# A hybrid attention encoder block: square sums in banks of their own, and a tail that begins with the gate products

## The chip, the cores and the metric

The kernel runs on one core of one Trainium2 chip, as one launch. The metric is the device time of that launch in microseconds (us). All data is float32.

## What is computed

One encoder layer over 16 learned meta tokens and 1024 real tokens of width 1024:

```
h    = LayerNorm(concat(meta, x))
q, k, v, z, gates, ... = split(h @ w_in)
NA   = neighbourhood attention on a 64-wide grid, 8 heads of 64
GDN  = bidirectional gated DeltaNet, 8 heads of 128:
         q, k, v = silu(conv5(q, k, v));  q, k = q/|q| * 128**-0.5, k/|k|
         per chunk: (I + M) solved for u, w; S = S*g + k^T v_new; o = q S + A v_new
         o = o / rms(o) * norm_w * silu(z), forward and backward scan added
mix  = (sigmoid(gate_na) * (NA @ w_na) + sigmoid(gate_gdn) * (GDN @ w_gdn)) @ w_out
h1   = LayerNorm(ALPHA * h + mix)
out  = LayerNorm(ALPHA * h1 + MoE(h1))       # 4 groups of 8 experts, top 2 of one group
```

|q| and |k| are norms over the 128 channels of a head, for each of the 1040 tokens.

## The kernel before

The engines are programmed one by one. Each runs its own list of instructions in order, and they meet through semaphores that count up (`wait_ge`, `then_inc`). The order on each engine is written out by hand. Loads and stores of the weights are issued by SyncE (SP) on one hardware queue.

**The middle stage (`deltanet`)** is a pipeline over heads. Round i has 24 slots t = 0 to 23, and in it four heads are at work: head i is projected and convolved (a), head i-1 has its triangular system inverted (b), head i-2 is scanned over its 8 chunks, three slots to a chunk (c), head i-3 is gated and stored (f). a holds for rounds 0 to 7, b for 1 to 8, c for 2 to 9, f for 3 to 10. For head i in round i:

- TensorE (PE) projects keys in slots 0 to 5, queries in 6 to 11, values in 12 to 17. Each third of the 1040 columns (347, 347, 346) is a *piece* and takes two slots, half of the contraction in each (L1032). A float32 matmul shows in the profile as two passes.
- ScalarE (ACT) copies each piece to SBUF (`fetch`, L1209). VectorE (DVE) does the 5 taps of the convolution (L1384, L1387), keys in slots 6 to 8, queries in 12 to 14, values in 18 to 20. ACT gives the tanh (L1226), DVE the silu (L1392).
- In slot 9 (keys) and 15 (queries) ACT squares them into `raw` (L1230). In slot 10 and 16 PE sums the squares over the channels with a matrix of ones (`square_sums`, L1040), a third of the tokens at a time. ACT takes the logarithm of each sum (`norms`, L1235) and then one exponential of -0.5 times it over all tokens (L1239 for keys, L1242 for queries); both functions need a table load of their own. DVE multiplies the result in (`normed`, L1396) in slot 11 and 17.

Pieces, square sums, the small matmuls of the meta tokens (`meta`) and of the output norm (`o_square_sums`) are numbered in one list, `piece`, and go to banks 0 and 1 in turn. `use(n)` makes PE wait until piece n-2 has been read by ACT. Banks 2 to 5 hold the inversion's products (`gram_of`, `turn`, `level_x`, `level_p`), and they are unused between slot 4, when keys and values are turned, and slot 14, the first level. Banks 6 and 7 belong to the scan. In the inversion each level is `level_x` on PE (L1104), a scaled copy by ACT (L1310), `level_p` (L1118, L1121), and an update by DVE (`level_up`, L1518 and on); the levels start in slots 14, 17 and 20. The scan has L1132, L1138, L1145 on PE with DVE and ACT between. GpSimd (POOL) makes masked copies beside them.

**The tail (`merge`)** begins with 16 merge steps: 8 blocks of 128 output channels, for each half of the tokens. A step is `gates(s)` on PE (16 matmuls of 512 columns with hT, L2189) into banks 0 and 1, ACT's tanh, `branches(s)` (12 matmuls, L2205 and L2207, with the attention output `ona` and the DeltaNet output `og`) into banks 2 and 3, and three DVE instructions (`merge_step`). Gate and branch weights have one buffer each, so SP issues the load of step s when the product of step s-1 is done. Ahead of the first step PE transposes columns of the second norm's rows and adds up a router bias (L2284, L2286), in turns with DVE. These need the eight loads counted by `rows_in`. SP's order of issue is: gate weights 0, `ona`, branch weights 0, both halves of `og`, the eight row loads, both halves of `w_out`, then the weights of the steps 1 and on. After the merge steps come output projection, norm, router, 32 experts in order with weights in a ring of four buffers, and the last norm.

## Time and profile before

| | |
|---|---|
| median of 3 runs | 2445.47 us (2442.52 to 2447.06) |
| the profiled execution | 2442.55 us |
| its span, first to last instruction | 2440.8 us |
| PE busy | 2198.1 us, 90% |
| VectorE, ScalarE, GpSimd busy | 1033.7, 642.7, 594.9 us |
| mean granted clock of TensorE | 0.951 of full speed |
| front stage | up to about 385 us |
| DeltaNet stage | about 385 to 1400 us |
| tail | about 1400 us to the end |

Busy time is the time in which an engine executes an instruction. For PE it is an upper bound, as passes overlap. The granted clock is given as a share of 2.4 GHz; 0.50 is 1.2 GHz. A timeline row gives start, duration, engine, line, operation, what it writes and reads, shape and count, and in brackets the idle time ahead of it with what released it. Rows of the same instruction are merged, with their count.

### The profile page before, as it was taken

To read this page: it belongs to the slowest core of one execution; us is meant where nothing else is said; L and a number is where in the kernel's file an instruction comes from. 1 tells how busy PE (TensorE), PEld (TensorE's weight loads), DVE (VectorE), ACT (ScalarE), POOL (GpSimd) and SP (SyncE) were. 2 spreads that over 40 slices of the span, in tenths; PEclk is the share of its full clock that TensorE was granted. 3 is DMA by queue.
4 is the path that set the end of the run, shared out by engine and by line. 5 is a ranking of instruction groups with operands and counts; after the bars stand their busy time and mean duration, and the time that the engine had idled before them with its cause. 6 is when DMAs were issued, how large, how long until landed. Compare 5 with 4: busy or idle time off the path is not lost. (4 is left out here: it accounts for less than half of the span.)

```text
span 2440.8 us, 24453 instructions
## 1 busy us (share of the span) xinstructions
PE 2198.1 (90%) x8320; PEld 1313.5 (54%) x8320; DVE 1033.7 (42%) x2285; ACT 642.7 (26%) x1569; POOL 594.9 (24%) x721
## 2 busy tenths in 40 slices
PE   5999998779989898999967659999999979999987
PEld 3566665556657665666656424444454544444443
DVE  5444453576676766666664200012112532111116
ACT  3333332333444444344433200000000011111110
POOL 7212400032433333333424110030111211321100
PEclk9999999989999999999979679999999979999999
DMA  7302101101021121111110072220223448988835
GB/s 249 81 10 52 36 27 48 41 25 53 25 62 39 53 64 31 56 31 56 31 40 22 14 267 72 79 95 18 73 95 99 169 155 319 345 322 305 324 139 210
DMA packets 131087, 258.13 MB, mean 106 GB/s; under 512 B 71008, under 2 KB 92832, under 8 KB 117392
## 3 DMA queue, kind: packets, MB, share of 16 engines
q1 hardware_dynamic: 114432, 236.53, 28.3%
q0 software_dynamic: 16528, 20.00, 2.6%
q8 instruction: 69, 1.13, 0.2%
q14 instruction: 58, 0.48, 0.1%
HBM read 236.89 MB, written 38.44 MB: 113 GB/s over the span
## 5 line engine op out<-in xcount | busy, mean ns | idle before, releaser
L1032 PE MATMUL gdn_bank<-hT,w_head 128*128 128x347 f32 (+2 forms) x1408 | 489.4, 494 | 9.9 <-ACT gdn_raw L1209 5.1
L1032 PEld LDWEIGHTS gdn_bank<-hT,w_head 128*128 128x128 f32 x1408 | 263.6, 195 | 165.1 <-issue 63.8
L2339 PE MATMUL tail_bank<-tail_arena 128*128 128x512 f32 x544 | 244.1, 602 | 2.2 <-DVE tail_arena L2075 1.2
L2189 PE MATMUL tail_bank<-hT,tail_arena 128*128 128x512 f32 x512 | 225.0, 598 | 0.0
L446 PE MATMUL front_bank<-hT,front_arena 128*128 128x347 f32 (+5 forms) x512 | 178.5, 494 | 0.0
L2339 PEld LDWEIGHTS tail_bank<-tail_arena 128*128 128x128 f32 x544 | 102.6, 194 | 120.1 <-issue 120.1
L2189 PEld LDWEIGHTS tail_bank<-hT,tail_arena 128*128 128x128 f32 x512 | 97.9, 192 | 121.7 <-issue 121.7
L1932 DVE SCALAR_TENSOR_TENSOR tail_arena<-tail_arena,tail_bank 128x512 f32<-128x512 f32 x32 | 20.6, 683 | 299.7 <-PE tail_bank L2207 299.7
L1657 POOL TENSOR_TENSOR gdn_q_decayed<-gdn_k_q,gdn_decay_tiles 128x128 f32<-128x128 f32 x128 | 76.5, 618 | 284.1 <-ACT gdn_decay_tiles L1315 246.0
L304 POOL DMA_DIRECT2D front_arena<-in_bias x192 | 101.5, 538 | 149.8 <-DVE front_arena L686 147.9
L446 PEld LDWEIGHTS front_bank<-hT,front_arena 128*128 128x128 f32 x512 | 94.4, 193 | 56.7 <-issue 26.0
L2357 PE MATMUL tail_bank<-tail_arena 128*128 128x512 f32 x272 | 122.5, 593 | 1.6 <-ACT tail_arena L2459 1.6
L1648 POOL TENSOR_TENSOR gdn_inverse_T_side<-gdn_inverse_T,con 128x512 f32<-128x512 f32 x48 | 79.3, 1659 | 164.7 <-DVE gdn_inverse_T L1505 57.3
L2081 DVE SCALAR_TENSOR_TENSOR tail_arena<-tail_arena,tail_bank 128x256 f32<-128x256 f32 x34 | 14.3, 421 | 233.1 <-ACT tail_arena L2453 233.1
L2207 PE MATMUL tail_bank<-tail_arena 128*128 128x512 f32 x256 | 112.5, 592 | 0.0
L2231 PE MATMUL tail_bank<-tail_arena 128*128 128x512 f32 x256 | 111.1, 593 | 0.0
L2417 ACT ACTIVATE tail_arena<-tail_bank 128x512 f32<-128x512 f32 x32 | 17.4, 594 | 346.2 <-PE tail_bank L2189 346.2
L2541 POOL DMA_INDIRECT s_y<-tail_arena,tail_y_index x32 | 31.8, 993 | 282.0 <-DVE tail_arena L2089 275.3
L1665 POOL TENSOR_TENSOR gdn_A_T_side<-gdn_A_T,con 128x128 f32<-128x128 f32 x128 | 99.8, 799 | 0.0
L1387 DVE SCALAR_TENSOR_TENSOR gdn_k_q<-gdn_raw,colv,gdn_k_q 128x1040 f32<-128x1040 f32 x64 | 84.5, 1321 | 1.3
L2207 PEld LDWEIGHTS tail_bank<-tail_arena 128*128 128x128 f32 x256 | 48.6, 190 | 61.2 <-issue 61.2
L2506 POOL TENSOR_TENSOR hT<-hT,tail_arena 128x1024 f32<-128x1024 f32 x8 | 19.2, 2403 | 249.6 <-DMA hT<-s_xn 249.6
(352 smaller groups left out, 3543.9 us busy)
## 6 DMA issues: line engine op xcount, KB each, us to landing
tail_arena<-in_w_gate_up SPq DMA_DIRECT2D x34, 2048.0 KB, 8.5
tail_arena<-in_w_down SPq DMA_DIRECT2D x34, 1024.0 KB, 11.8
w_head<-in_w_gdn SPq DMA_DIRECT2D x32, 512.0 KB, 4.0
tail_arena<-in_w_merge SPq DMA_DIRECT2D x16, 1024.0 KB, 5.0
tail_arena<-in_w_merge SPq DMA_DIRECT2D x16, 768.0 KB, 4.5
gdn_decay_rows<-s_rows SPq DMA_DIRECT2D x8, 1024.0 KB, 7.2
gdn_decay_tiles<-s_rows SPq DMA_DIRECT2D x128, 64.0 KB, 3.4
tail_arena<-s_y SPq DMA_DIRECT2D x8, 1024.0 KB, 11.9
```

What stands on the lines that cost most here:

```text
L304: eng.dma_start(dst, src).then_inc(bias_in[half][p % 2], 16)
L446: ins = pe.matmul(bank[6 + e % 2][:, 0:n], w[:, p % 2, c, m, :], hT[:, c, a:a + n], start=(c == 0), stop=(c == DC - 1))
L1032: ins = pe.matmul(abank(n)[:, 0:hi - lo], w[:, ld % 2, c, :], hT[:, c, lo:hi], start=(c == 0), stop=(c == DC - 1))
L1387: v.scalar_tensor_tensor(dst, src[:, j:j + L], taps[:, j:j + 1], dst, ALU.mult, ALU.add).then_inc(conv, 1)
L1648: g.tensor_tensor(et[:, bs, :], ft[:, h % 2, bs, :], four(side(k)), ALU.mult).then_inc(et_d, 1)
L1657: g.tensor_tensor(qd[:, n % 2, d, :], kq[:, h % 3, 1, tok(tile_of(d, s))], rt[:, n % 3, d, :], ALU.mult).then_inc(qd_d, 1)
L1665: g.tensor_tensor(at[:, n % 2, d, :], atc[:, h % 2, tile_of(d, s), :], incl[:, d, :], ALU.mult).then_inc(at_d, 1)
L2189: ins = pe.matmul(bank[q][:, :], w_gate[:, DC * q + c, :], hT[:, c, META + HALF * k:META + HALF * k + HALF], start=(c == 0), stop=(c == DC ...
L2207: ins = pe.matmul(bank[3][:, :], w_branch[:, NPAIR + c, :], og[k][:, c, :], start=(c == 0), stop=(c == GH - 1))
L2231: ins = pe.matmul(bank[MIX[t][f]][:, :], merged[k][:, c, P * (t % 4):P * (t % 4) + P], wo[:, c, HALF * f:HALF * f + HALF], start=(c == 0), ...
L2339: ins = pe.matmul(bank[2 + b % 2][:, :], xT[:, b % 2, c, :], w_up[b % RING][:, c, :], start=(c == 0), stop=(c == DC - 1))
L2357: ins = pe.matmul(bank[5 + f2][:, :], hidT[:, b % 2, f, :], w_dn[b % RING][:, f, HALF * f2:HALF * f2 + HALF], start=(f == 0), stop=(f == F ...
```

## The change

In the middle stage the key sums leave the list of pieces. They are written to banks 2, 3 and 4 in slot 10, and ACT's logarithms of them count on a semaphore of their own, for which the first `level_x` of slot 14 waits; PE waits ahead of them for the turned keys and values of slot 4. The query sums stay in banks 0 and 1: the first in slot 16 ahead of the last projection piece, the second and third in slot 17 behind it. ACT's logarithms follow the same order, and its exponential for the queries stands in slot 17.

In the tail the transpose and the bias product of PE move behind gates(2) and gates(4), DVE's part of them ahead of merge steps 2 and 4. SP issues gate weights 0, `ona`, branch weights 0 and the first half of `og`; after gates(0) the gate weights 1 and the eight row loads; after branches(0) the branch weights 1, the second half of `og` and `w_out`; then the weights of the steps 2 and on.

```diff
-                if a and t in (10, 16):
-                    for k in range(3):
-                        piece["sq", i, int(t == 16), k] = len(piece)
+                if a and t == 16:
+                    piece["sq", i, 0] = len(piece)
                 if a and t < 18:
                     piece["p", i, t // 6, t // 2 % 3] = len(piece)
+                if a and t == 16:
+                    for k in (1, 2):
+                        piece["sq", i, k] = len(piece)
...
+            def key_sums(i):
+                pe.wait_ge(squared, 2 * i + 1)
+                if i:
+                    pe.wait_ge(kt_in, 2 * i)
+                    pe.wait_ge(vt_in, 2 * i)
                 for k, (lo, hi) in enumerate(CHUNK):
-                    b = use(piece["sq", i, m, k])
-                    pe.matmul(b[:, 0:hi - lo], ones, raw[:, (3 * i + m) % 2, 2 + lo:2 + hi], start=True, stop=True).then_inc(a_done, 1)
+                    pe.matmul(bank[SQ[k]][:, 0:hi - lo], ones, raw[:, 3 * i % 2, 2 + lo:2 + hi], start=True, stop=True).then_inc(k_sum, 1)
+
+            def query_sums(i, ks):
+                pe.wait_ge(squared, 2 * i + 2)
+                for k in ks:
+                    lo, hi = CHUNK[k]
+                    b = use(piece["sq", i, k])
+                    pe.matmul(b[:, 0:hi - lo], ones, raw[:, (3 * i + 1) % 2, 2 + lo:2 + hi], start=True, stop=True).then_inc(a_done, 1)
...
                     pe.wait_ge(kt_in, 2 * h + bt + 1)
+                    pe.wait_ge(k_log, 3 * min(h + 2, GH))
...
-                    if a and t in (10, 16):
-                        square_sums(i, int(t == 16))
+                    if a and t == 10:
+                        key_sums(i)
+                    if a and t == 16:
+                        query_sums(i, (0,))
                     if a and t < 18:
                         project(i, t // 6, t // 2 % 3, t % 2)
+                    if a and t == 17:
+                        query_sums(i, (1, 2))
...
             gate_weights(0)
             sp.dma_start(ona, io["ona"].rearrange("q p t -> p q t")).then_inc(ona_in, 16)
             branch_weights(0)
-            for k in range(2):
+            def og_half(k):
                 sp.dma_start(og[k], io["og"].rearrange("h p t -> p h t")[:, :, HALF * k:HALF * k + HALF]).then_inc(og_in[k], 16)
+
+
+            og_half(0)
+            sp.wait_ge(gate_done, 1)
+            gate_weights(1)
...
+            sp.wait_ge(branch_done, 1)
+            branch_weights(1)
+            og_half(1)
             for f in range(2):
                 sp.dma_start(wo[:, :, HALF * f:HALF * f + HALF], io["w_out"][:, :, HALF * f:HALF * f + HALF]).then_inc(wo_in[f], 16)
-            for s in range(1, STEPS_M):
+            for s in range(2, STEPS_M):
...
             for s in range(DC):
                 gates(s)
+                if s == 2:
+                    norm1_columns()
+                if s == 4:
+                    router_bias()
                 branches(s)
```

ACT's `norms` is split in the same way into `key_norms(i)` in slot 10, which waits on `k_sum` and counts `k_log`, and `query_norms(i, ks)` in slots 16 and 17. DVE's work ahead of the merge steps becomes `columns()` before merge step 2 and `router_bias()` before step 4.

## Rows read from the trace of the kernel before

**Rows 1.** The page, part 1: busy time, share and instructions of each engine.

```profile
PE 2198.1 (90%) x8320; PEld 1313.5 (54%) x8320; DVE 1033.7 (42%) x2285; ACT 642.7 (26%) x1569; POOL 594.9 (24%) x721
```

**Rows 2.** Timeline of SP's issues at the tail's start: gate weights, og, w_out.

```profile
1401.72 0.34 SPq L1827 DMA_DIRECT2D tail_arena<-in_w_merge  x1
...
1403.14 7.65 SPq L1850 DMA_DIRECT2D tail_arena<-s_og  x2
...
1420.26 6.84 SPq L1858 DMA_DIRECT2D tail_arena<-in_w_out  x2
```

**Rows 3.** Issue to landing of L1827 (gate weights), L1850 (og) and L1858 (w_out).

```profile
DMA to landing us min/median/max: 4.9/5.0/5.2
...
DMA to landing us min/median/max: 16.2/18.5/20.7
...
DMA to landing us min/median/max: 15.6/18.2/20.9
```

**Rows 4.** Timeline of PE at the tail's start.

```profile
1430.75 0.28 PE L2284 MATMUL tail_bank<-con,tail_arena 16*128 16x16 f32 x1 [38.94 <-DMA tail_arena<-in_ln_b]
...
1433.32 16.59 PE L2189 MATMUL tail_bank<-hT,tail_arena 128*128 128x512 f32 x32
1449.74 3.60 PE L2205 MATMUL tail_bank<-tail_arena 128*128 128x512 f32 x8
...
1460.05 13.90 PE L2189 MATMUL tail_bank<-hT,tail_arena 128*128 128x512 f32 x32
```

**Rows 5.** Busy time by stretch: PE, PEld, DVE, ACT, POOL, granted clock, DMA share, GB/s.

```profile
1433.32:1438.42 5.10, 5.10 (x7) 2.17 (x8) 0.51 (x4) 0.00 (x0) 3.65 (x3) 0.50 1.05 387
...
1403.00:1440.40 37.40, 7.81 (x14) 3.65 (x15) 2.61 (x10) 0.00 (x0) 6.18 (x3) 0.52 1.02 387
```

**Rows 6.** Groups by line: PE's square sums, busy and mean, idle and its releasers.

```profile
L1040 PE MATMUL gdn_bank<-gdn_raw,con 128*128 128x347 f32 (+1 forms) x96 | 48.0, 606 | 30.5 <-ACT gdn_raw L1230 18.9 <-ACT gdn_raw L1235 9.7 <-ACT gdn_meta_v_new L1282 1.7
```

**Rows 7.** Timeline of PE in round 2: key sums, query sums, the next level.

```profile
583.65 1.72 PE L1040 MATMUL gdn_bank<-gdn_raw,con 128*128 128x347 f32 x4 [0.81 <-ACT gdn_raw L1230]
...
587.07 2.49 PE L1032 MATMUL gdn_bank<-hT,w_head 128*128 128x346 f32 x8
...
613.35 0.85 PE L1040 MATMUL gdn_bank<-gdn_raw,con 128*128 128x347 f32 x2 [0.27 <-ACT gdn_meta_v_new L1282]
...
615.90 2.49 PE L1032 MATMUL gdn_bank<-hT,w_head 128*128 128x346 f32 x8
...
622.79 1.95 PE L1104 MATMUL gdn_bank<-gdn_inverse_side,gdn_M_level_T 128*128 128x128 f32 x16
```

**Rows 8.** Stretches from the key sums on, rounds 5, 3 and 1 (columns of rows 5).

```profile
926.89:934.50 7.61, 7.55 (x15) 4.14 (x16) 1.72 (x9) 6.11 (x10) 0.00 (x0) 0.57 0.20 31
697.84:703.93 6.09, 6.02 (x14) 3.31 (x15) 1.72 (x9) 5.30 (x10) 0.00 (x0) 0.72 0.18 33
481.64:490.51 8.87, 8.87 (x22) 5.22 (x22) 2.22 (x7) 5.34 (x7) 0.33 (x2) 0.74 0.20 30
```

**Rows 9.** Timeline of ACT in round 2: query logarithms, exponential, copies of the level.

```profile
613.32 1.28 ACT L1235 ACT_TABLE_LOAD   x1
614.61 0.99 ACT L1235 ACTIVATE gdn_raw<-gdn_bank,con 128x347 f32<-128x347 f32 x2
...
617.96 1.16 ACT L1242 ACTIVATE gdn_raw<-gdn_raw,con 128x1040 f32<-128x1040 f32 x1
...
623.88 2.17 ACT L1310 ACTIVATE gdn_decays_X<-gdn_bank,tabx 128x128 f32<-128x128 f32 x8 [0.43 <-PE gdn_bank L1104]
```

**Rows 10.** Timeline of DVE in round 2: the first update of slot 18.

```profile
631.26 0.69 DVE L1518 TENSOR_TENSOR gdn_inverse<-gdn_inverse,gdn_bank 128x512 f32<-128x512 f32 x1 [3.27 <-PE gdn_bank L1121]
```

**Rows 11.** Timeline of DVE in round 0: queries normalised, first tap of the values.

```profile
436.97 1.24 DVE L1396 TENSOR_TENSOR gdn_k_q<-gdn_k_q,gdn_raw 128x1040 f32<-128x1040 f32 x1 [7.64 <-ACT gdn_raw L1242]
439.06 0.76 DVE L1384 TENSOR_SCALAR gdn_v<-gdn_raw,colv 128x1040 f32<-128x1040 f32 x1 [0.85 <-ACT gdn_raw L1209]
```

**Rows 12.** Timeline of DVE in round 1: queries normalised.

```profile
517.92 2.31 DVE L1396 TENSOR_TENSOR gdn_k_q<-gdn_k_q,gdn_raw 128x1040 f32<-128x1040 f32 x1
```

More of the change, by code:

```diff
@@ L876, in deltanet @@
         A0, BX, BP, CB, OB = 0, (2, 3), (4, 5), 6, 7
+        SQ = (2, 3, 4)
         CHUNK = ((0, 347), (347, 694), (694, L))
@@ L2281, in tables, with norm1_columns, router_bias @@
                 ins.then_inc(table_d, 1)
[L2283 to L2286 removed]
+            def norm1_columns():
+                pe.wait_ge(rows_in, 16 * 8)
+                pe.transpose(bank[5][:, 0:2 * DC], gb[:, :], ident[0:2 * DC, 0:2 * DC]).then_inc(cols_T, 1)
+            def router_bias():
+                pe.wait_ge(prep, 3)
+                pe.matmul(bank[6][:, 0:NL], C("ones"), br[:, 1, :], start=True, stop=True).then_inc(bias_sum, 1)
             for s in range(DC):
                 gates(s)
+                if s == 2:
+                    norm1_columns()
+                if s == 4:
+                    router_bias()
                 branches(s)
```

76 lines of the change are left out of this document (42 added, 34 removed).

## The prediction

> **What bounds the kernel now.** I read the page first: TensorE (PE) is busy for 90% of the span [rows 1], so time can come only from stretches in which PE waits or runs at the lower of its two clocks, and a saving on another engine counts only where PE waits for it. The change touches two places, so I then read the timelines of SP and PE at the start of the tail, and the groups and timelines around the square sums of the middle stage (L1040).
>
> At the start of the tail PE stands still for 38.94 us. What ends the wait is the last of the eight small row loads (L1856) [rows 4]; before the first gate product stand a transpose and a bias matmul that need those rows. The first gate weights, which are all that the gate product itself needs besides hT, were issued at 1401.72 [rows 2], and such a load lands 4.9 to 5.2 us after its issue [rows 3], at about 1406.8. The gates begin at 1433.32 [rows 4]. That is the large item.
>
> In the middle stage the square sums cost PE 48.0 us of work and 30.5 us of waiting, of which 18.9 is for the squares (L1230; not touched), 9.7 for the logarithms that free the two alternating banks, and 1.7 for a copy (L1282) [rows 6].
>
> **The tail, step by step.** In times of the trace of before, shifts of the middle stage left out:
> - gates(0) starts at 1406.8. In before it took 1449.74 - 1433.32 = 16.42 us [rows 4], because its first 5.10 us ran at a granted clock of 0.50, the 1.2 GHz level [rows 5]. PE has been idle before it here too, so I take 16.4 again: end at 1423.2.
> - branches(0) needs the attention output, its weights and the first og half. That half is issued at 1403.14 and lands after 16.2 us at the least [rows 2, 3], at 1419.3: hidden behind gates(0) by 3.9 us. It takes 1460.05 - 1449.74 = 10.31 us [rows 4], so it ends at 1433.5.
> - gate_weights(1) is issued when gates(0) ends, 1423.3, lands by 1428.4, hidden by branches(0). The eight row loads follow in its shadow; nothing on PE needs them before gates(2) ends.
> - gates(1) runs 13.7 us (gates(1) of before starts at 1460.05; its 32 passes read 13.90, with the last one's end overlapping) to 1447.2, and branches(1) to 1457.5. branch_weights(1) has 13.7 us to land: hidden.
> - The tight step: after branches(0), at 1433.6, SP issues branch weights (0.79 MB), the second og half (2.10 MB) and w_out (4.19 MB), and gate_weights(2) (1.05 MB) only at 1447.3, when gates(1) ends. All go through one queue. The queue moved 387 GB/s when full [rows 5], so 8.13 MB need 21.0 us; with 1.3 us from the issue to the first bytes (1401.72, 1403.00) and 1.4 from the last bytes to the landing (1440.4, 1441.8), gate_weights(2) is there at about 1457.3, against 1457.5 when PE asks. Slack 0.2 us. That w_out's halves, issued from 1420.26 on, land only 15.6 and 20.9 us after issue [rows 2, 3] shows that a load waits for those in front. Bounds: 0 if it doesn't; 3 us if the rate is a seventh lower. I take 0.3.
> - The transpose and bias matmul move behind gates(2) and gates(4), VectorE's (DVE's) column work before merge steps 2 and 4, where DVE has three instructions in a step of 24 us. In before this prelude took 1430.75 to 1433.32, 2.57 us [rows 4], mostly ping-pong between PE and DVE. Now PE only issues two short instructions: between 0 and 2.57, I take 0.4. Queued behind DVE's wait for the transpose is merge step 2, which waits for branches(2) anyway. GpSimd's (POOL's) scaling of rows and its small store come later, but skip rows are needed only from step 8.
> Sum: 1433.3 - 1406.8 = 26.5, less 0.3 and 0.4: **25.8 us**. From gates(2) on each step is PE back to back, and later stages wait for events in it, so I carry it whole.
>
> A rule of the Trainium skill speaks on the tight step: "DMA: Bandwidth & Descriptors", section "Queues, rings and completion order", says each engine takes the descriptors of its ring in order. By it gate_weights(2) has to queue behind w_out whole, so the stall is the 0.3 (to 3) of above; without it, 0. The landings of w_out [rows 3] agree.
>
> **Key sums.** They go to banks 2, 3, 4, free at that point of the inversion, so the second and third no longer wait for a logarithm. Eight passes of 347 columns take 2.49 us with the last one's end [rows 7], some 0.29 each; six passes back to back are 1.75, with a restart 1.87, before the next product starts. In round 2 the block took 587.07 - 583.65 = 3.42 [rows 7]: gain 1.55; round 4 shows the same. In rounds 3 and 5 to 7 the block lies in a dip of the clock, and the wait is mostly hidden by it: from the first sum to the end of the next half product is 6.09 us at a clock of 0.72, 4.38 us of full-clock work, where 1.87 + 2.33 = 4.20 is needed: gain 0.2. Rounds 5 to 7 have 7.61 us at 0.57, 4.34: gain 0.15 to 0.35, as the last part runs at the lower clock or not. Round 1 has 8.87 at 0.74, 6.56 where 6.53 is needed: 0 [rows 8]. Round 0 has one such wait where round 2 has two, so half of 1.55: 0.7 (an estimate). Sum 0.7 + 1.55 + 0.2 + 1.55 + 3 x 0.35 = **5.0 us**. The new wait of level_x for the key logarithms stands four slots later than these are made: free. DVE works on from the scan's matmul (L1132) with no idle up to the inversion, so the gain carries.
>
> **Query sums, rounds 2 to 7.** One sum stays in slot 16, two go behind the half product of slot 17. In round 2 the projection can start when the copy of meta piece 7 is read, as the second sum did, 613.35, instead of 615.90 [rows 7]: 2.45 us earlier (restart counted). Then at the end of slot 17 come two sums, 0.6 each, and the third sum's bank waits for the copy of the projection just finished, 0.2 us: 1.4. Net gain **1.04 a round**: level_x starts at 621.75 instead of 622.79 [rows 7]. What is late next is ScalarE (ACT): its Exp, done at 619.1 in before [rows 9], now needs the last sum (621.1): logarithm to 622.5, table load 1.28, Exp 1.16: done at 624.95, 5.8 us later. Behind it on ACT are the level's copies, 623.88 in before [rows 9], now 624.95 to 627.1; PE reads them at 628.2: 1.1 us spare. Behind it on DVE is the normalisation, then the scan's residual and two convolution taps: free at 629.1. PE's result for the next level_up comes at 631.26 - 1.04 = 630.2; DVE had idled 3.27 us before it [rows 10]. So it is covered, with about 1.1 us to spare; without cover it would cost up to 5.8 a round. Six rounds: 6.2 us.
>
> **Query sums, rounds 0 and 1.** Round 0 has nothing to cover it. DVE starts on the values at 439.06, just after it had normalised the queries (436.97) [rows 11]. Now Exp ends at about 440.8, normalising 1.24 us later, so the values start at 442.05: **3.0 us lost**, and the chain through tanh, the meta tiles and the next round waits for it. In round 1 DVE is the bound after slot 17 (normalising starts at 517.92 and takes 2.31, against 1.24, because POOL works beside it [rows 12]). It would start at 520.15, 2.2 later, but with POOL finished it and the next taps run at full speed. Bounds -2.2 and +0.9, I take 0.
>
> Middle stage: 5.0 + 6.2 - 3.0 + 0 = **8.2 us**.
>
> The Trainium skill has a rule against this part: "ScalarE: Activation LUTs", section "What ACT_TABLE_LOAD costs", gives 1.28 us for the load and 1.38 more for a drain at each switch. By it Exp would end 1.4 later, DVE at 630.5 after PE at 630.2, and six rounds would gain 2 us less; the trace shows the load of 1.28 at 613.32 and the logarithm at 614.61 [rows 9], nothing between, so the sum stays.
>
> **Sum.** 25.8 + 8.2 = 34.0 us. The profiled execution took 2442.55 (span 2440.8), so 2408.5; the median of the runs is 2.9 above it, so the median should come to **2411**.
>
> **Rivals.**
> - *The start of the tail gives less.* gates(0) could stay at the 1.2 GHz level throughout: a pass took 0.85 us there (5.10 for 6) and 0.43 at full clock [rows 4, 5], so 27.4 instead of 16.4, 11 us lost: 2422. Or gate_weights(2) comes 3 us late: 2414. For it: PE idles long before; against: the clock rose after 5.10 us of work in before. Chance 0.12.
> - *The late query norms reach PE.* POOL beside it makes DVE's normalisation longer (2.31 in round 1 against 1.24), or Exp ends later than worked out, and the 1.1 us of cover goes. At 2 us exposed a round, 6 x 2 + 2.2 in round 1: 2425. Chance 0.10. (The drain of the Trainium skill's page "ScalarE: Activation LUTs", above, would be such a delay.) It decides the sign only if the middle stage loses more than the tail gives: 25.8 + 5.0 - 3.0 = 27.8, so (27.8 + 6.2)/6 = 5.7 us exposed a round would be even; the full 5.8 in each round and 2.2 in round 1 ends at 2446 to 2450, same or slower. Chance 0.01.
> - *The clock dips move.* Rounds 5 to 7 have dips of about 6 us, worth 3 us each, rounds 2 and 4 of about 2.6 (the round 5 row of [rows 8] covers one). If PE's shorter waits shorten the dips: 8 us better, 2403; if rounds 2 and 4 get long ones: 4 us worse, 2415. Chance for beyond 2405: 0.07.
> - *The change does nothing in the tail*, because another wait holds gates(0): but only the gate weights are waited for, so 2437, 0.01.
>
> **How the numbers follow.** The forecast's own case (2405 to 2417) has 0.69; its range takes the unknowns: stall 0 to 3, prelude 0 to 2.2, round 1 -2.2 to +0.9, dips a few us either way. To leave out no more than 2 in 10, I take 2403 to 2426, which holds the first and most of the second and third rival. Within 0.2% (4.9 us) is about what this kernel's measurement can't tell from no change: faster 0.98, same 0.01, slower 0.01.
>
> **What would show it.** In the timeline of the changed kernel: gates(0) starting some 5 us after the first SP issue of the tail; PE without idle to gates(2), or a wait for in_w_merge there; key sums x6 with no wait for L1235's successor; level_x about 1 us earlier than the sums allowed; in round 0 the values' first tap 3 us later. Wrong would be: DVE's level_up released by DVE's own queue and not by PE in rounds 2 to 7, or clock 0.50 over the whole of gates(0).

## The result, and the profile after

The changed kernel takes 2401.58 us (median of 4 runs, 2400.59 to 2403.50), the kernel before beside it 2444.73 (4 runs, 2442.52 to 2447.06): a ratio of 0.9822, 95% interval 0.9809 to 0.9836, 43.2 us less. The forecast was 2411.0 with a range of 2403 to 2426, so the gain was under-sized by 9.4 us and the time lies 1.4 us below the range. Of the 9.4 us, 7.6 lie between the profiled executions (2408.5 forecast, 2400.91 measured); the other 1.8 lie between the profiled execution and the median, for which the forecast added 2.5 us where the changed kernel has 0.7. The profiled execution took 2400.91 us, against 2442.55 before; its TensorE clock averages 0.959 against 0.951.

On the page, part 1, TensorE works for 8.6 us less than in [rows 1], with the same 8320 instructions; the higher mean clock fits that, as less of the work ran at the lower clock.

```profile
PE 2189.5 (91%) x8320; PEld 1312.9 (55%) x8320; DVE 1030.0 (43%) x2285; ACT 641.9 (27%) x1569; POOL 588.6 (25%) x721
```

**The tail.** Timeline of SP's issues, then of PE, at its start; these answer to [rows 2, 4].

```profile
1384.72 0.34 SPq L1857 DMA_DIRECT2D tail_arena<-in_w_merge  x1
...
1406.65 0.33 SPq L1857 DMA_DIRECT2D tail_arena<-in_w_merge  x1
...
1417.82 5.52 SPq L1896 DMA_DIRECT2D tail_arena<-in_w_out  x2
1430.68 0.34 SPq L1857 DMA_DIRECT2D tail_arena<-in_w_merge  x1
```

```profile
1389.84 16.78 PE L2235 MATMUL tail_bank<-hT,tail_arena 128*128 128x512 f32 x32 [15.04 <-DMA tail_arena<-in_w_merge]
1406.45 3.60 PE L2251 MATMUL tail_bank<-tail_arena 128*128 128x512 f32 x8
...
1416.75 13.90 PE L2235 MATMUL tail_bank<-hT,tail_arena 128*128 128x512 f32 x32
...
1440.79 13.90 PE L2235 MATMUL tail_bank<-hT,tail_arena 128*128 128x512 f32 x32
1454.62 0.24 PE L2331 MATMUL tail_bank<-con,tail_arena 16*128 16x16 f32 x1
1454.78 3.70 PE L2251 MATMUL tail_bank<-tail_arena 128*128 128x512 f32 x8
```

gates(0) starts 5.12 us behind SP's first issue (1389.84 - 1384.72), where it stood 31.60 behind it before (1433.32 - 1401.72): 26.48 us. From there to the transpose TensorE has no idle in brackets, gates(2) included, which SP issues at 1430.68 and PE begins at 1440.79. The transpose takes 0.24 us between gates(2) and branches(2).

One small loss stands at the very end. From the end of TensorE's last instruction to the end of the span pass 11.3 us in the four profiles with the old order on TensorE and 12.3 in all eleven in which TensorE begins the tail with the gate products. The last store is issued 7.24 us behind TensorE's end in both, and takes 3.6 us to land instead of 2.6. The order of the loads isn't the reason, as tail_pe_only below shows it too; what is stays open.

**The middle stage.** Timeline of PE in round 2, key sums and query sums; these answer to [rows 7].

```profile
587.91 2.02 PE L1047 MATMUL gdn_bank<-gdn_raw,con 128*128 128x347 f32 x6 [0.78 <-ACT gdn_raw L1249]
589.76 2.49 PE L1036 MATMUL gdn_bank<-hT,w_head 128*128 128x346 f32 x8
...
616.04 2.59 PE L1036 MATMUL gdn_bank<-hT,w_head 128*128 128x346 f32 x8 [0.27 <-ACT gdn_meta_v_new L1308]
...
623.04 1.56 PE L1054 MATMUL gdn_bank<-gdn_raw,con 128*128 128x347 f32 x4
624.43 1.95 PE L1119 MATMUL gdn_bank<-gdn_inverse_side,gdn_M_level_T 128*128 128x128 f32 x16
```

The six passes of the key sums run through, 1.85 us to the next product (587.91 to 589.76) where it was 3.42. The last sums of o, four passes, took 1.98 us here and 3.78 at half clock (the 1.2 GHz level) before: that is the step between the gain at this mark and at SP's first issue. The sign that the prediction named as wrong is absent: in round 2 VectorE's update of slot 18 still waits for TensorE, 1.25 us where it was 3.27 [rows 10].

```profile
632.91 0.69 DVE L1548 TENSOR_TENSOR gdn_inverse<-gdn_inverse,gdn_bank 128x512 f32<-128x512 f32 x1 [1.25 <-PE gdn_bank L1136]
```

Where the gain comes from is best seen from one instruction a stretch: the start in the profile before less the start in the profile of the other kernel, and the growth of this difference from stretch to stretch. The marks are the first key sums; the first product on the meta keys, at the end of round 0; the first matmul L1145 (v_new_to_end with the transposed keys) of every scan step, which is L1160 in the changed kernel; the last sums of o; SP's first issue of the tail; and the end of PE's last instruction, which leaves out the 0.96 us that the new tail loses behind it. "Keys" are the two scan steps around the key sums of rounds 2 to 7, "queries" the two behind them. All in us, positive is a gain on the kernel before:

| kernel | start | round 0 | round 1 | keys, rounds 2 to 7 | sum | queries, sum | rounds 8 to 10 | to SP | tail, to PE's end |
|---|---|---|---|---|---|---|---|---|---|
| forecast | 0 | -2.3 | 0 | 1.55 0.2 1.55 0.35 0.35 0.35 | 4.35 | 6.2 | 0 | 0 | 25.8 |
| after | 1.17 | -2.55 | -2.92 | 1.61 0.41 1.61 1.74 0.35 3.38 | 9.10 | 6.30 | 4.10 | 1.79 | 25.61 |
| again | 3.77 | -2.55 | 0.08 | 1.56 1.91 -0.08 2.04 3.40 1.72 | 10.55 | 6.21 | 0.36 | 0.39 | 26.62 |
| middle_only | 1.76 | -2.54 | -0.46 | 1.56 0.55 1.60 1.81 3.40 3.41 | 12.33 | 6.31 | 1.67 | -0.02 | 0.25 |
| keys_only | 0.34 | 0.70 | -0.31 | 1.57 1.88 1.58 3.40 3.38 3.38 | 15.19 | 0.00 | 1.83 | 1.78 | 2.03 |
| tail_only | 3.75 | 0.01 | -2.68 | 0.00 0.09 0.00 0.05 0.04 0.03 | 0.21 | -0.09 | 0.17 | 0.38 | 26.86 |
| tail_pe_only | 0.69 | 0.01 | -0.30 | -0.01 -1.46 -1.78 0.12 0.06 0.04 | -3.03 | 0.01 | 0.15 | 0.37 | 13.47 |
| together_r01 | 0.27 | 0.71 | -0.38 | 1.57 0.54 1.62 1.80 3.40 3.41 | 12.34 | 6.29 | 1.75 | 0.38 | 26.75 |
| fill_before | -1.32 | 0.02 | -0.31 | 0.04 0.35 0.04 1.85 1.85 1.82 | 5.95 | -0.03 | 1.45 | 0.38 | -0.37 |
| fill_after | 2.00 | -2.55 | -0.48 | 1.36 1.68 1.37 3.19 3.17 3.15 | 13.92 | 6.27 | 0.25 | 0.37 | 25.84 |
| act_delay1 | 1.01 | -2.55 | 0.03 | 1.56 1.92 -0.08 2.03 3.41 1.72 | 10.56 | 6.20 | 0.34 | 0.39 | 26.56 |
| act_delay3 | 2.30 | -2.55 | -0.42 | 1.57 1.87 1.58 3.39 3.39 3.40 | 15.20 | -1.10 | -0.84 | -0.01 | 27.14 |
| fill_end | -2.71 | -2.55 | -0.55 | 1.57 0.54 1.61 1.81 3.42 3.41 | 12.36 | 6.27 | -5.45 | -6.66 | 27.11 |
| best | 3.65 | 0.74 | 2.04 | 1.60 1.91 1.60 3.42 3.40 3.40 | 15.33 | 6.19 | 0.41 | -0.01 | 24.09 |
| best2 | -1.30 | 0.75 | 2.07 | 1.61 1.92 1.61 3.45 3.41 3.40 | 15.40 | 6.28 | 0.33 | 0.37 | 29.20 |

The row "forecast" has the forecast's own terms (round 0 is 0.7 - 3.0). The first column is code that no kernel here changes, but for two added products in best and best2.

The key blocks are what the forecast missed most, and their length takes few values. Busy time of the two scan steps by stretch (the columns are those of [rows 5]: length, PE, PEld, DVE, ACT, POOL, granted clock, DMA share, GB/s), first the kernel before in rounds 4, 5 and 6:

```profile
799.61:827.89 28.28, 24.12 (x101) 16.10 (x100) 20.80 (x55) 12.11 (x26) 4.37 (x8) 0.94 0.17 39
914.07:944.17 30.10, 25.50 (x101) 16.70 (x100) 20.80 (x55) 12.33 (x26) 4.37 (x8) 0.89 0.16 37
1030.17:1060.25 30.08, 25.47 (x102) 16.68 (x100) 20.80 (x55) 12.33 (x26) 4.37 (x8) 0.89 0.18 45
```

and the changed kernel in rounds 4 to 7:

```profile
799.79:826.46 26.67, 22.14 (x102) 15.32 (x101) 20.88 (x55) 12.00 (x26) 4.38 (x8) 1.00 0.18 43
911.58:939.94 28.36, 23.83 (x102) 16.26 (x101) 20.81 (x55) 12.33 (x26) 4.38 (x8) 0.94 0.16 38
1024.88:1054.61 29.73, 25.20 (x102) 16.98 (x101) 20.81 (x55) 12.34 (x26) 4.37 (x8) 0.89 0.18 43
1139.56:1166.25 26.69, 23.57 (x101) 16.52 (x100) 20.88 (x55) 11.88 (x26) 4.38 (x8) 0.94 0.17 42
```

A mean clock of 0.94 over such a block is 3.4 us at the 1.2 GHz level (28.28 x 0.06 x 2), 0.89 is about twice that, and 1.00 is none. The block before was 28.3 or 30.1 long (28.6 in round 3); the block after is 26.7, 28.4 or 29.7 (28.2 in round 3).

Where the half clock lies in the block decides what it costs. In the changed kernel it stands 6.7 us into the block of round 7, whose length is the same as at a whole clock, and 12.8 us into that of round 5, which is 1.7 us longer (by stretch, round 7 and then round 5):

```profile
1146.29:1149.70 3.41, 3.41 (x9) 2.44 (x10) 3.17 (x11) 1.38 (x2) 0.89 (x3) 0.50 0.00 0
924.42:927.83 3.41, 3.41 (x6) 2.15 (x7) 1.70 (x9) 3.18 (x7) 0.00 (x0) 0.50 0.18 41
```

TensorE is busy throughout both. In round 7 its waits behind the stretch shrink, as the timelines show (round 7, then round 5): the wait for the residual is gone, and the one for the squares is 0.81 us instead of 1.41. In round 5 the half clock begins with the key sums, behind these waits.

```profile
1150.72 0.61 PE L1153 MATMUL gdn_bank<-gdn_residual,gdn_inverse_T_beta 128*128 128x128 f32 x4
...
1152.39 2.02 PE L1047 MATMUL gdn_bank<-gdn_raw,con 128*128 128x347 f32 x6 [0.81 <-ACT gdn_raw L1249]
```

```profile
922.04 0.68 PE L1153 MATMUL gdn_bank<-gdn_residual,gdn_inverse_T_beta 128*128 128x128 f32 x4 [0.81 <-DVE gdn_residual L1578]
...
924.39 3.71 PE L1047 MATMUL gdn_bank<-gdn_raw,con 128*128 128x347 f32 x6 [1.41 <-ACT gdn_raw L1249]
```

### The profile page after: what moved, and what is told of

Same layout as the page of the kernel before. It is cut to its first block and busy times, and to the rows that moved or that the text cites. A ratio compares the mean times of both kernels' runs of the same rounds, so it can differ in the third digit from the quotient of the medians.

```text
span 2399.1 us, 24475 instructions
## 1 busy us (share of the span) xinstructions
PE 2189.5 (91%) x8320; PEld 1312.9 (55%) x8320; DVE 1030.0 (43%) x2285; ACT 641.9 (27%) x1569; POOL 588.6 (25%) x721
## 5 line engine op out<-in xcount | busy, mean ns | idle before, releaser
L2393 PEld LDWEIGHTS tail_bank<-tail_arena 128*128 128x128 f32 x544 | 102.4, 193 | 120.0 <-issue 120.0
L446 PEld LDWEIGHTS front_bank<-hT,front_arena 128*128 128x128 f32 x512 | 95.2, 194 | 57.3 <-issue 26.9
L2127 DVE SCALAR_TENSOR_TENSOR tail_arena<-tail_arena,tail_bank 128x256 f32<-128x256 f32 x34 | 14.3, 421 | 232.8 <-ACT tail_arena L2507 232.8
L2471 ACT ACTIVATE tail_arena<-tail_bank 128x512 f32<-128x512 f32 x32 | 17.4, 594 | 320.5 <-PE tail_bank L2235 320.5
L1695 POOL TENSOR_TENSOR gdn_A_T_side<-gdn_A_T,con 128x128 f32<-128x128 f32 x128 | 93.8, 752 | 0.0
L2253 PEld LDWEIGHTS tail_bank<-tail_arena 128*128 128x128 f32 x256 | 48.6, 190 | 61.2 <-issue 61.2
L2277 PEld LDWEIGHTS tail_bank<-tail_arena 128*128 128x128 f32 x256 | 48.3, 190 | 58.8 <-issue 58.8
```

The source lines that it names most:

```text
L446: ins = pe.matmul(bank[6 + e % 2][:, 0:n], w[:, p % 2, c, m, :], hT[:, c, a:a + n], start=(c == 0), stop=(c == DC - 1))
L1695: g.tensor_tensor(at[:, n % 2, d, :], atc[:, h % 2, tile_of(d, s), :], incl[:, d, :], ALU.mult).then_inc(at_d, 1)
L2253: ins = pe.matmul(bank[3][:, :], w_branch[:, NPAIR + c, :], og[k][:, c, :], start=(c == 0), stop=(c == GH - 1))
L2277: ins = pe.matmul(bank[MIX[t][f]][:, :], merged[k][:, c, P * (t % 4):P * (t % 4) + P], wo[:, c, HALF * f:HALF * f + HALF], start=(c == 0), ...
L2393: ins = pe.matmul(bank[2 + b % 2][:, :], xT[:, b % 2, c, :], w_up[b % RING][:, c, :], start=(c == 0), stop=(c == DC - 1))
```

## The experiments

**The parts alone.** The first two kernels split the diff between its hunks: the middle stage's (the functions key_sums, query_sums, key_norms, query_norms and their slots) and the tail's (SP's order, columns(), norm1_columns(), router_bias()).

*Tail only:*

> The kernel before with the tail's part of the change alone (order of SP's loads, the place of the transpose and of the router's bias). Theory (the tail gives its 25.8 us and the middle stage, untouched, gives nothing): 2419 us, that is 25.7 us under the kernel before, with SP's first tail issue at 1401.7 as before and gates(0) about 5.1 us behind it. Rival (the tail's gain rests on where the middle stage left the clock): anything from 2414 to 2430, with gates(0)'s row still near 16.4 us if the tail itself is not at fault.

Measured: 2417.18 us (2414.94 to 2420.74), 26.1 less than the kernel before beside it (2443.3), ratio 0.990 [0.9882, 0.9918]. Behind SP's first issue it gains 26.86 us (table), and 25.9 with the 0.96 us that are lost at the end. The theory holds. Two things in its row concern the middle stage, whose code is untouched here: the key blocks repeat the kernel before to 0.09 us, and round 1 is 2.68 us longer all the same.

*Middle stage only:*

> The kernel before with the middle stage's part alone (keys' sums in three banks of the inversion, queries' sums over two slots). Theory A (what the trace of after shows, 17 us, belongs to this part, some 7 us of it true waits and copies and some 10 us stretches of half clock that fall elsewhere): 2427 us, with the stretches of half clock where the changed kernel has them, since the middle stage's instructions are the same. Rival B (the prediction's 8.2 us is what this part gives, and the rest came from something between the two parts): 2435 to 2437 us.

Measured: 2421.44 us (2419.03 to 2423.22), ratio 0.9909 [0.9892, 0.9926], 21.9 less, where theory A had 2427 and rival B 2435 to 2437. Rival B is out, and theory A holds in what it says of the part: the gain belongs to it, and more than 17. It fails in its time, by 5.6 us, and in that the stretches of half clock were not where the changed kernel has them: round 1 cost 0.46 instead of 2.92, and round 6 gave 3.40 instead of 0.35, with the same instructions. The two parts alone gain 48.0 us together and the whole change 43.2; the table puts most of the difference into the start and the key blocks, which move by as much between two executions of one kernel (rows "after" and "again").

*Keys' part only.* The middle stage of the changed kernel on the old tail, with all three query sums in slot 16 ahead of the projection. PE's part of the edit, against the changed kernel (the numbering of the pieces and ACT's part follow it):

```
-                    if a and t == 16:
-                        query_sums(i, (0,))
+                    if a and t == 16:
+                        query_sums(i, (0, 1, 2))
                     if a and t < 18:
                         project(i, t // 6, t // 2 % 3, t % 2)
-                    if a and t == 17:
-                        query_sums(i, (1, 2))
```

> The kernel before with the keys' sums in the inversion's banks alone; all three sums of the queries stay in slot 16 ahead of the projection. Sum of the working: keys 5.0 us, so 2440 us at an unchanged clock. Per round the keys' gains of rounds 0, 2 and 4 (0.7, 1.55, 1.55) should stand as in the changed kernel; the queries' 1.04 us in rounds 2 to 7 should be gone, and so should the losses of round 0 (2.5 us) and of round 1 (3.0 us). If the place of the half clock is what gives rounds 5, 7 and 8 to 10 their surplus, the surplus here is another one than the changed kernel's 10 us (between 0 and 12, so 2428 to 2440); if the surplus is a true wait that the keys' part takes away, rounds 5 and 7 show 1.7 and 3.4 us here too.

Measured: 2420.78 us (2418.13 to 2425.0), ratio 0.9912 [0.9891, 0.9932], 22.5 less than before and below all that was expected (2440, or 2428 with the surplus). The keys give 0.70 in round 0, as forecast, and 15.19 in rounds 2 to 7, where the forecast had 4.35. The queries' 6.3 us are gone, and so is round 0's loss. Round 1's 3.0 us are gone too, but they are also gone in middle_only, which has the split: the split does not cost them. In the times, the queries' part shows nothing: with it (middle_only) the kernel takes 2421.44 us, without it 2420.78. Its 6.3 us less the 3.3 that it costs in round 0 are known from the marks alone.

**What the half clock in the key blocks follows.** To the kernel before, and in the same way to the changed one, products of no use are added where TensorE waits in rounds 2 to 7, in a bank that is free:

```
+            def fill(i, n):
+                pe.wait_ge(vt_in, 2 * i)
+                pe.wait_ge(kt_in, 2 * i)
+                for k in range(n):
+                    pe.matmul(bank[4][:, :], ones, hT[:, k, 0:HALF], start=True, stop=True)
...
+                    if a and c and t == 9:
+                        fill(i, 4)
                     if c:
                         scan(i - 2, t // 3, t % 3)
...
+                        if c and t == 10:
+                            fill(i, 2)
                         square_sums(i, int(t == 16))
```

> The kernel before with work added and nothing taken away: in rounds 2 to 7 TensorE does four products of 128x512 of no use ahead of slot 9's scan step (it waits 2.3 us there for the state) and two ahead of the keys' sums (1.4 us of waiting), into a bank that is free. Theory (the half clock over the keys' block of rounds 5, 6 and 7, 6 to 7 us each in the kernel before, follows on these waits, and is what the changed kernel's surplus came from): the clock stays whole over the keys' blocks, each 6 to 7 us at half becomes 3 less, rounds 2 to 4 give about 1.5 each, some 12 us in all: 2432 us. Rival (the clock has nothing to do with TensorE's idle time there, or falls anyway): 2443 to 2448, the added products costing up to 1 us a round where they overrun the wait.

Measured: 2438.68 us (10 runs, 2433.2 to 2442.6), ratio 0.9978 [0.9965, 0.9990], against 2443.96. Work was added and the kernel got faster by 5.3 us, less than half of what the theory had (2432). The key block of round 6, by stretch, once filled and once not (tail_only, whose middle stage is that of the kernel before):

```profile
1029.49:1057.72 28.23, 27.22 (x113) 17.51 (x112) 20.79 (x55) 12.22 (x26) 4.37 (x8) 1.00 0.16 38
```

```profile
1029.04:1059.08 30.04, 25.44 (x102) 16.65 (x101) 20.79 (x55) 12.35 (x26) 4.38 (x8) 0.89 0.17 42
```

The clock is 1.00 in all six blocks, and all six are 28.2 us long. So the half clock there goes when TensorE's waits ahead of and in the block are filled, as the theory said. The waits alone don't bring it: in round 4 the changed kernel waits 2.32, 0.81 and 1.41 us ahead of the key sums at a whole clock. Rounds 2 to 4 gave only 0.04, 0.35 and 0.04, not the 1.5 each that I had put down, as the half clock of rounds 2 and 4 (3.4 us) lies where it costs nothing. The filled kernel's timeline of PE in round 6 shows what the half clock had covered, a wait of 1.01 us for a logarithm:

```profile
1042.63 1.39 PE L1040 MATMUL gdn_bank<-gdn_raw,con 128*128 128x347 f32 x4
1045.04 0.85 PE L1040 MATMUL gdn_bank<-gdn_raw,con 128*128 128x346 f32 x2 [1.01 <-ACT gdn_raw L1245]
1045.72 2.49 PE L1032 MATMUL gdn_bank<-hT,w_head 128*128 128x346 f32 x8
```

*The same fill in the changed kernel:*

> The changed kernel with the same fill as the filled kernel before: four products of 128x512 ahead of slot 9's scan step and two ahead of the keys' sums in rounds 2 to 7. With the clock whole over the keys' blocks in both, the difference of the two filled kernels is the change alone, without the clock. Theory (the forecast's terms are right at a whole clock): 0.7 less 3.0 in round 0, nothing in round 1, keys 4.35 and queries 6.2 in rounds 2 to 7, about 10.5 from round 2 to round 7, against the 15.4 that the changed kernel shows over the kernel before. Rival (the surplus of rounds 5 and 7 is a true wait): 15 here as well. Time, with the tail: 2402 to 2406.

Measured: 2399.95 us (2397.87 to 2400.82), ratio 0.9825 [0.9807, 0.9844]. Its block of round 6:

```profile
1019.39:1046.30 26.91, 26.91 (x113) 17.70 (x112) 20.89 (x55) 12.12 (x26) 4.37 (x8) 1.00 0.17 40
```

At a whole clock the change alone is worth 13.92 - 5.95 = 7.97 us in the keys of rounds 2 to 7, 1.33 in every round, and 6.3 in the queries: 14.3 where the theory had 10.5 and the rival 15. Neither was right, and the rival was nearer. Of the surplus over the forecast's 4.35, about 3.6 us are the wait for the logarithm, which exists in every round at a whole clock, and the rest is half clock.

**The changed kernel once more.**

> The changed kernel once more, nothing edited. Theory (the places of the half clock in rounds 1 and 8 to 10 and in the key block of round 6 are chance, or rest on sub-microsecond shifts ahead of them, while the rest repeats): rounds 2 to 5 and 7 show the same gains to 0.3 us, round 1, round 6 and rounds 8 to 10 may differ by 2.5, 3 and 3 us; 2396 to 2404. Rival (the half clock's places are a property of the kernel): every marker within 0.5 us of the first profile, 2400 to 2402.

Measured: 2398.09 us, a single run, 2.5 us below the lowest of the four. The theory holds for rounds 1, 6 and 8 to 10 and fails in that rounds 3, 4 and 7 moved as well, by 1.5 to 1.7 us each way: the same program shows 1.61 in round 4 in one profile and -0.08 in the other. Such patterns repeat across kernels: the six key blocks of act_delay1 give what those of "again" give, to 0.02 us, and middle_only, together_r01 and fill_end share another pattern. Its key block of round 6, 29.73 in the first profile:

```profile
1019.31:1045.99 26.68, 22.14 (x102) 15.32 (x101) 20.90 (x55) 12.02 (x26) 4.37 (x8) 1.00 0.20 46
```

**The queries' split in rounds 0 and 1.** The changed kernel, with the condition that the split needs a later round:

```
-                        query_sums(i, (0,))
+                        query_sums(i, (0, 1, 2) if i < 2 else (0,))
```

> The changed kernel with all three query sums of rounds 0 and 1 in slot 16 ahead of the projection, as before; rounds 2 to 7 stay split. Theory: the split itself lost 2.5 us net in round 0 (3.0 without the keys' gain) and 3.0 us in round 1, so this gives up to 6 us, 2396 us. Rival (round 1's 3.0 us are half clock that fell into it, not the split): round 0 gives 3.0 and round 1 nothing, 2398.5 us; and the half clock of the rounds behind may be placed anew, 2394 to 2404.

Measured: 2399.22 us (2395.37 to 2405.3), ratio 0.9830 [0.9805, 0.9854]; the difference to the changed kernel is within the spread of the runs. The marks are sharper than the times: round 0 is 0.71 instead of -2.55, so the split costs 3.26 us there, and round 1 is -0.38 against -0.46 with the split (middle_only): nothing. The rival holds.

**The spare time of the queries' exponential.** In the changed kernel, rounds 2 to 7, three copies or one ahead of the last exponential, each in place and followed by a wait for its own end:

```
+                    if i >= 2:
+                        for k in range(3):
+                            act.activation(r, r, ACT.Copy).then_inc(lag, 1)
+                            act.wait_ge(lag, 3 * (i - 2) + k + 1)
                     act.activation(r, r, ACT.Exp, scale=-0.5, bias=eps[:, 3:4]).then_inc(rn, 1)
```

> The changed kernel with three copies in place of the query rows on ScalarE ahead of the queries' last exponential (about 3.3 us later) in rounds 2 to 7. The forecast's sum hid 5.8 us of delay of that exponential behind work, with 1.1 us to spare. Theory (the spare is 1.1 us, then TensorE waits): 2.2 us a round, 13 us in all, 2415 us. Rival (the norms are needed much later than the copies behind them on ScalarE): 2402 to 2405. Rival (the spare is already gone in the changed kernel): 3.3 us a round, 2422 us.

> The changed kernel with one copy (1.07 us) ahead of the queries' last exponential in rounds 2 to 7. Three copies (3.2 us) cost 1.24 us a round, so the spare time would be 2.0 us and one copy should cost nothing: each round's gain from its key block to its end stays at 1.05 us. Rival (every copy costs its share, 0.4 us): 0.65 us.

Measured: 2403.43 us (2401.27 to 2409.54) and 2400.97 us (one run). A copy took 1.07 us; with the wait for its end, three put the exponential off by 3.31 us and one by 1.10. Three cost 1.24 us a round, from 1.05 to -0.19, so 3.31 - 1.24 = 2.07 us were spare if each us beyond the spare costs one, and one copy costs 0.02. It is a threshold, at 2.1 us and not at 1.1. The time of the three copies lies where the first rival had it, 2402 to 2405, but not for its reason: the loss of 7.4 us is in the table, and the keys gave 15.2 us in this profile, 6 more than in the first one of the changed kernel. In the timeline of PE the wait shows with three copies in round 2:

```profile
628.45 0.49 PE L1133 MATMUL gdn_bank<-gdn_decays_X,gdn_inverse_T_side 128*128 128x128 f32 x2 [0.96 <-ACT gdn_decays_X L1340]
```

**Half of the tail's change.** The kernel before with the new order on PE and DVE and the old order of SP's loads.

> The kernel before with half of the tail's change: TensorE and VectorE begin with the gate products and take the transpose and the bias at steps 2 and 4, but SP's loads keep their old order, so gate_weights(1) is issued behind all of them, w_out included. Theory (loads land in the order of their issue, so gate_weights(1) lands about 4 us behind the 31.6 us at which the last of the others is in): gates(0) starts 5 us behind SP's first issue as in the changed kernel, gates(1) has to wait some 4 us, and the part gives 21 to 23 us of the 25.7: 2421 us. Rival (SP's order matters little, the weights are in in time): 2417, the same as the whole tail part. Rival (branches(0) waits for og behind the rows): under 15 us of gain, 2430.

Measured: 2431.96 us (2431.76 to 2436.38), ratio 0.9958 [0.9942, 0.9975]. Timelines of PE and SP:

```profile
1409.13 16.33 PE L2197 MATMUL tail_bank<-hT,tail_arena 128*128 128x512 f32 x32 [15.25 <-DMA tail_arena<-in_w_merge]
...
1445.88 16.72 PE L2197 MATMUL tail_bank<-hT,tail_arena 128*128 128x512 f32 x32 [10.12 <-DMA tail_arena<-in_w_merge]
```

```profile
1423.09 6.15 SPq L1858 DMA_DIRECT2D tail_arena<-in_w_out  x1
1429.28 5.21 SPq L1827 DMA_DIRECT2D tail_arena<-in_w_merge  x1
```

gates(0) starts early, as said, but the part gives 13.5 us and not 21 to 23. SP is held up in issuing w_out itself, so the second gate weights are issued only at 1429.28, take 5.21 us to issue instead of 0.33, and are there 16.6 us after the issue began. PE waits 10.12 us, not 4, and gates(1) then starts at half clock again: 16.72 where 13.90 is needed. The two together are 12.9 of the 13.4 us that are missing to tail_only. The third rival's size is right, its reason (branches(0) waits) is not. With PE's order changed, the order of the loads is thus worth 13.4 us more, as much as PE's order gave; the loads' order alone, with PE's old one, was not run.

The Trainium skill's "DMA: Bandwidth & Descriptors", section "Queues, rings and completion order", has each DMA engine take its ring's descriptors in order; the 16.6 us of these weights against 4.9 to 5.2 for the first ones [rows 3] agree.

**More fill, and a faster version.** In the changed kernel, small products behind each phase of the scan in rounds 8 and 9, and forty at the end of the stage:

```
+                        if i == GH + 1 and t >= 2 or i == GH and 5 <= t < 14:
+                            spare(i, (2, 3, 4)[t % 3])
+                        if i == ROUNDS - 1:
+                            spare(i, 40)
```

> The changed kernel with products of no use added on TensorE in rounds 8 and 9 (two, three and four of 128x256 behind the three phases of a scan step, slots 5 to 13 of round 8 and from slot 2 of round 9) and forty at the end of the middle stage, in the wait for the tail's first weights. Theory (the half clock of rounds 8 to 10, some 60 us of it, follows on short waits of TensorE between small products): the granted clock of 1240 to 1400 rises from 0.80 to over 0.9, a step of the scan at half clock is 1.5 us longer than at full, so 5 to 10 us less, and 1 to 2 us at the head of the tail: 2392 us. Rival (the chain there runs over VectorE and ScalarE, and what is put in only delays it): 2402 to 2410.

Measured: 2413.82 us (2412.73 to 2415.66), ratio 0.9877 [0.9861, 0.9894], 12 us slower than the changed kernel. The clock did rise, as the busy time from the first product on the meta keys of round 8 to the last sums of o shows, in the changed kernel and then in this one (columns as above):

```profile
1230.29:1372.82 142.53, 105.05 (x517) 81.07 (x517) 67.43 (x180) 45.99 (x130) 45.11 (x69) 0.82 0.09 23
```

```profile
1228.55:1380.63 152.08, 132.55 (x704) 104.23 (x705) 64.76 (x180) 46.47 (x130) 44.47 (x69) 0.93 0.09 22
```

But at 0.93 instead of 0.82 the stretch is 9.5 us longer: in a chain that waits for VectorE and ScalarE at each step, what is put in delays more than the clock gives. The forty products, 17.4 us of work, held SP's first issue back: that step of the table is 8.4 us worse than in the changed kernel (-6.66 against 1.79). The rival holds.

*Combined* (parts of the edit are shown): the first two rounds unsplit, fill of three and one in rounds 2 to 7, fill in the waits of rounds 0 and 1 (bank 6, unused until round 2), and products ahead of gates(0), eight in the first version and three in the second.

```
+            def idle_fill(n):
+                for k in range(n):
+                    pe.matmul(bank[CB][:, :], ones, hT[:, k, 0:HALF], start=True, stop=True)
...
+                    if i == 1 and t == 2:
+                        idle_fill(6)
...
+            for k in range(3):
+                pe.matmul(bank[7][:, :], C("ones"), hT[:, k, 0:HALF], start=True, stop=True)
             for s in range(DC):
                 gates(s)
```

> The changed kernel with the queries' sums of rounds 0 and 1 back in one slot (3 us in round 0), and products of no use in TensorE's waits: three and one in rounds 2 to 7, 2 and 8 ahead of the keys' sums of rounds 0 and 1, 6 in round 1's slot 2, 16 about its level products, and 8 in the tail ahead of the first gate weights. Theory (half clock after a wait costs half of its length where TensorE is the bound): round 1 shows 20 us of half clock and gains up to 5, the tail's first gate products 2.9, the keys' blocks 0 to 5: 2387 us. Rival (what is put in delays as much as the clock gives): 2396 to 2402.

> The last combination with three products instead of eight ahead of the tail's first gate weights (eight took 10.1 us at half clock and held gates(0) back 6.7 us past the weights' landing, for 2.7 us gained in gates(0) at whole clock). Theory: three take 3.8 us at half clock, end about when the weights land, and gates(0) is at half for some 4 us less: 5 us better than the last combination, 2388 us. Rival (the clock rises only behind a longer stretch of products, so gates(0) is as long as in the changed kernel): 2390.

Measured: 2392.88 us (2391.08 to 2396.69), ratio 0.9801 [0.9780, 0.9821], and 2388.51 us (5 runs, 2383.62 to 2391.36), ratio 0.9768 [0.9747, 0.9790]: 56.7 us less than the kernel before and 13 less than the changed one. The first lies between its theory (2387) and its rival (2396 to 2402); the second fits its theory (2388). Its rival's 2390 lies within the spread too, but gates(0) does not stay as long as the rival had it. In both profiles all key blocks stand at the shortest value, 26.7 us, and a clock of 1.00, which gives no more than the luckiest unfilled executions (15.4 against 15.2). Round 1 stands 2.4 us better than in together_r01, which has no fill (2.04 against -0.38), where the theory had up to 5. In the tail, timelines of PE, eight products and then three:

```profile
1373.42 10.08 PE L2363 MATMUL tail_bank<-hT,con 128*128 128x512 f32 x16 [9.96 <-PEq L158]
1383.34 13.90 PE L2260 MATMUL tail_bank<-hT,tail_arena 128*128 128x512 f32 x32
```

```profile
1377.85 4.38 PE L2363 MATMUL tail_bank<-hT,con 128*128 128x512 f32 x6 [9.96 <-PEq L158]
1382.96 14.00 PE L2260 MATMUL tail_bank<-hT,tail_arena 128*128 128x512 f32 x32 [0.72 <-DMA tail_arena<-in_w_merge]
```

Eight take 10.1 us, the first 6.0 of them at half clock, and hold gates(0) back by 5.0 us behind the landing of its weights (not the 6.7 of my expectation); it then runs 13.9 us: the tail gives 24.1. With three, gates(0) starts when its weights land and runs 14.0 us at a whole clock, instead of 16.78: the tail gives 29.2 instead of 26.6.

## Why the prediction was wrong

The direction and the large term stood; the clock that the sum of the middle stage took as given did not. Through the steps:

- *The tail, 25.8 us*: right within 1 us. 26.48 at the start of gates(0) against 26.5 forecast; to the end of PE's work 25.6 in the first profile and 26.6 to 27.1 in the five others with the whole tail change and no fill. "I carry it whole" missed the 0.96 us that go behind it, which leaves 24.7 and 25.6 to 26.2. gates(0) took 16.6 us to the next product (16.4 forecast). The tight step was as tight as forecast: gate_weights(2) landed 9.7 us after its issue at 1430.68 (issue to landing, L1857), 0.4 us before gates(2) starts at 1440.79, and PEld is shown waiting 0.3 us for it.
- *Query sums, rounds 2 to 7, 6.2 us*: right, 1.02 to 1.06 in every round of every kernel that has them undelayed. The cover of ScalarE's later exponential was there, 2.1 us of it and not 1.1. As the times alone don't show this part (keys_only), the step is right by the marks.
- *Round 0, -3.0 + 0.7*: right to 0.3. The queries are normalised 2.32 us later than in [rows 11] although the stage began 1.17 earlier (timeline of DVE in round 0 of the changed kernel), and the keys' 0.70 stands in keys_only.

```profile
439.29 1.24 DVE L1426 TENSOR_TENSOR gdn_k_q<-gdn_k_q,gdn_raw 128x1040 f32<-128x1040 f32 x1 [11.83 <-ACT gdn_raw L1268]
440.44 0.75 DVE L1414 TENSOR_SCALAR gdn_v<-gdn_raw,colv 128x1040 f32<-128x1040 f32 x1
```

- *Round 1, 0 within -2.2 and +0.9*: right as a step, though the profile of the changed kernel shows -2.92. The same kernel shows 0.08 in another execution, and tail_only, whose round 1 is the old one, shows -2.68. It is the half clock, laid otherwise: the stretch has some 34 us of it in the first profile and 27 in the second.
- *Key sums, 5.0 us*: this is the step that failed. Rounds 2 and 4 (1.55) were right, in the profiles where the block keeps its clock. For rounds 3 and 5 to 7 the prediction said that "the block lies in a dip of the clock, and the wait is mostly hidden by it", and took 0.2 and 0.35 with the dip left as it was. But the half clock was not a given of these rounds. It hung on TensorE's waits (fill_before takes it away by filling them), and the change took one of these waits away. That this is why it then fell elsewhere, or not at all, is argued and not shown; that it did is in the table. At a whole clock every round has the full wait to give, 28.2 us against 26.9 (26.7 unfilled), so 1.3 to 1.5 each; and where 6.8 us of half clock become none, or 3.4 early in the block, it shortens by 1.8 more: 30.1 to 26.7 is 3.4. With 3.4 us late in the block it is 28.4, 1.7 less than before. The forecast's 0.35 came true once in the first profile, in round 6, the one long block that kept its 6.8 us of half clock.
- *Rounds 8 to 10 and what lies around, 0*: 4.10 and 1.79 in the first profile, 0.36 and 0.39 in the second of the same kernel (mean clock of rounds 8 to 10 0.84 and 0.80). This part of the 9.4 us is not the change's.

Of the first profile's 15.2 us at the last sums of o against 8.2 forecast, +4.75 are the key blocks, +4.1 rounds 8 to 10, +1.2 the start and -2.9 round 1; 1.8 more lie on the way to SP's issue. The largest single term is thus the mis-sized key sums, 9.1 us measured for 4.35; the others nearly all belong to the one execution. The rival that came true is the third, the dips move: its 8 us better and 2403 fit the result, and its chance of 0.07 was low beside what followed: the key blocks gave more than the forecast in every kernel that has the change. I had the mechanism in a rival ("if PE's shorter waits shorten the dips") and a fixed clock in the sum, and the two cannot both be taken from the same trace. What stays open is why the half clock falls into one block and not into the next in two executions of one kernel, and how much of the distance between the median and 2411 is such chance; the profiled blocks tell only which values there are.

The Trainium skill's "TensorE: Matmul & The Clock Gate", section "Part 1: The HAM clock gate", says that the watch on activity isn't started by the kernel and that its phase differs from run to run. The two profiles of the changed kernel agree in that they differ, 1.61 and -0.08 us in the same block; that this phase is the cause no run here shows.

## What to carry to other kernels

A wait that lies behind or within a stretch of half clock can be hidden by it in the trace, and a change that shortens TensorE's waits can take both away: price such a wait at a whole clock, and again with the half clock gone, and put the range between them. Before a few us of a stretch are put down to an edit, compare the same stretch in a second profile of the same kernel. When loads are issued from one queue, the order of issue is part of the critical path: here the early start of compute gave 13.5 us of 26.9 while its second load stood behind a large one.

## What the runs showed of the hardware

- Half clock is not paid for everywhere. A key block of the changed kernel lasts 26.7 us at a clock of 1.00 (round 4) and at 0.94 (round 7), since the 3.4 us of half clock stand ahead of TensorE's waits for other engines, which shrink by as much; 3.4 us that begin with the key sums, behind these waits (round 5), make it 28.4.
- Products of no use made a kernel faster: six 128x512 products in a key block's waits raised its clock from 0.89 to 1.00 and shortened it from 30.0 to 28.2 us.
- Issuing has a price behind large loads: the same gate weights took SP 0.33 us to issue with the queue free and 5.21 us behind w_out.
